# Attention in a decoder block: eight slots for a tile's statistics, four for its output rows

## The diff under test

Statistics get eight slots in place of four and output rows four in place of two. There are four semaphores for landed stores, one for each slot of the output rows, in place of two. VectorE therefore waits for the stores of tile t-8 before it writes the statistics of tile t (before: t-4), and ScalarE for those of tile t-4 before it copies the output rows of tile t (before: t-2). PSUM buffers, order of instructions on each engine, loads and stores are as they were.

```diff
+    OUTS, STATS = 4, 8
...
-        stats = st.sb("stats", [P, 4, 2, HEADS])
+        stats = st.sb("stats", [P, STATS, 2, HEADS])
...
-        o_sb = st.sb("o_sb", [P, 2, AW])
+        o_sb = st.sb("o_sb", [P, OUTS, AW])
...
-        stored = [st.sem("stored0"), st.sem("stored1")]
+        stored = [st.sem(f"stored{r}") for r in range(OUTS)]
...
-                    if c == 0 and t >= 4:
-                        dve.wait_ge(stored[t % 2], 32 * (t // 2 - 1))
+                    if c == 0 and t >= STATS:
+                        dve.wait_ge(stored[t % OUTS], 32 * ((t - STATS) // OUTS + 1))
...
-                    if t >= 2:
-                        act.wait_ge(stored[t % 2], 32 * (t // 2))
-                    act.activation(o_sb[:, t % 2, :], o_ps[:, t % 2, :], ACT.Copy).then_inc(o_copied, 1)
+                    if t >= OUTS:
+                        act.wait_ge(stored[t % OUTS], 32 * (t // OUTS))
+                    act.activation(o_sb[:, t % OUTS, :], o_ps[:, t % 2, :], ACT.Copy).then_inc(o_copied, 1)
...
-                    sp.dma_start(o_dram[b][tokens(dil, m), :], o_sb[:, t % 2, :]).then_inc(stored[t % 2], 16)
+                    sp.dma_start(o_dram[b][tokens(dil, m), :], o_sb[:, t % OUTS, :]).then_inc(stored[t % OUTS], 16)
...
-                for u in range(2):
-                    sp.wait_ge(stored[u], 32 * (len(tiles) // 2))
+                for u in range(OUTS):
+                    sp.wait_ge(stored[u], 32 * (len(tiles) // OUTS))
```

More of the change, by code:

```diff
@@ L598, in lowest @@
                                                         in1=bias[:, b % 2, h, (2 - blocks) * P:], scale=1.0, scalar=3e38,
-                                                        op0=ALU.add, op1=ALU.min, accum_out=stats[:, t % 4, 0, h:h + 1])
+                                                        op0=ALU.add, op1=ALU.min, accum_out=stats[:, t % STATS, 0, h:h + 1])
                     last.then_inc(sm_ready, 1)
@@ L629, in exponentials @@
                         row = probs[:, n % PROBS, half, 0:blocks * P]
-                        last = act.activation(row, row, ACT.Exp, scale=-1.0, bias=stats[:, t % 4, 0, h:h + 1],
-                                              accum_out=stats[:, t % 4, 1, h:h + 1])
+                        last = act.activation(row, row, ACT.Exp, scale=-1.0, bias=stats[:, t % STATS, 0, h:h + 1],
+                                              accum_out=stats[:, t % STATS, 1, h:h + 1])
                     last.then_inc(p_ready, 1)
@@ L667, in store @@
                     sp.wait_ge(o_copied, t + 1)
-                    sp.dma_start(o_dram[b][tokens(dil, m), :], o_sb[:, t % 2, :]).then_inc(stored[t % 2], 16)
-                    sp.dma_start(stats_dram[b][tokens(dil, m), :], stats[:, t % 4, :, :].rearrange("p a h -> p (a h)"))\
-                        .then_inc(stored[t % 2], 16)
+                    sp.dma_start(o_dram[b][tokens(dil, m), :], o_sb[:, t % OUTS, :]).then_inc(stored[t % OUTS], 16)
+                    sp.dma_start(stats_dram[b][tokens(dil, m), :], stats[:, t % STATS, :, :].rearrange("p a h -> p (a h)"))\
+                        .then_inc(stored[t % OUTS], 16)
                 for g in range(RING):
```

## The computation

```python
def dilated_branch(q, k, v, slopes, window, dil):
    ...
    s = jnp.einsum('bhrnqd,bhrnkd->bhrnqk', qb, kk) * (hd ** -0.5)
    s = s - slopes[...] * (dist * dil)
    s = jnp.where(valid, s, NEG_INF)
    lse = jax.nn.logsumexp(s, axis=-1)
    p = jnp.exp(s - lse[..., None])
    o = jnp.einsum('bhrnqk,bhrnkd->bhrnqd', p, vv)
    return o, lse          # merged over the branches, weighted by softmax(lse)
```

## Baseline

| | us |
|---|---|
| time, median of 3 runs (lowest to highest) | 3363.84 (3349.46 to 3367.56) |
| the profiled execution: its own time | 3364.83 |
| its span in the trace | 3362.9 |
| TensorE busy | 2946.9 (88%) |
| VectorE busy | 1699.0 (51%) |
| ScalarE busy | 1400.0 (42%) |
| mean granted TensorE clock | 0.932 of full |

### One profiled run, no edit

The page is one execution under the profiler, slowest core; times in us unless marked ns, Lnnn a source line. Parts: engine busy times, 40 slices in busy tenths (PEclk is TensorE's granted clock), DMA queues, the critical chain, the costliest instruction groups (busy, mean ns, idle before and its releaser), DMA issues. The chain is left out here.

```text
span 3362.9 us, 53674 instructions
## 1 busy us (share of the span) xinstructions
PE 2946.9 (88%) x14990; PEld 2448.9 (73%) x14991; DVE 1699.0 (51%) x3049; ACT 1400.0 (42%) x2164; POOL 1000.2 (30%) x1232
## 2 busy tenths in 40 slices
PE   7899969996995699747869999999999999999980
PEld 6777758985883477536658888888887878888870
DVE  3212257655771344556645555555565555555536
ACT  2112246653330344421124545555565555555532
POOL 1000000000220011327624444444444445444434
PEclk9999989966997899968989999999999999999995
DMA  3233264434653221253467788888888888888746
GB/s 126 83 119 149 114 232 150 152 118 147 192 185 122 85 69 69 94 172 88 101 236 224 225 226 259 238 248 245 243 267 263 241 251 249 239 242 244 225 100 217
DMA packets 197607, 609.66 MB, mean 181 GB/s; under 512 B 34761, under 2 KB 67018, under 8 KB 167810
## 3 DMA queue, kind: packets, MB, share of 16 engines
q1 hardware_dynamic: 131890, 378.88, 32.3%
q0 software_dynamic: 55312, 186.49, 23.2%
q10 hardware_dynamic: 10304, 42.99, 3.3%
HBM read 437.88 MB, written 170.39 MB: 181 GB/s over the span
## 5 line engine op out<-in xcount | busy, mean ns | idle before, releaser
L101 PE MATMUL exp_gu<-exp_gu_hi,exp_xt_hi 128*128 x1280 | 514.5, 402 | 6.5 <-DVE exp_gu_lo L2227 5.4
L103 PE MATMUL exp_gu<-exp_gu_hi,exp_xt_lo 128*128 x1280 | 501.4, 392 | 0.0
L102 PE MATMUL exp_gu<-exp_gu_lo,exp_xt_hi 128*128 x1280 | 499.3, 390 | 0.0
L2227 DVE TENSOR_TENSOR exp_gu_lo<-exp_raw_gu,exp_gu_hi (+1 forms) x128 | 293.6, 2295 | 165.7 <-ACT exp_gu_hi L2165 165.7
L2293 POOL TENSOR_TENSOR exp_gate_tile<-exp_gate_tile 128x1 f32<-128x1 f32 x160 | 90.1, 563 | 777.5 <-DMA acc<-exp_out,exp_put_rows 563.8
L2294 POOL DMA_INDIRECT acc<-exp_out,exp_put_rows x160 | 272.4, 1702 | 31.6 <-issue 23.5
L101 PEld LDWEIGHTS exp_gu<-exp_gu_hi,exp_xt_hi 128*128 128x128 f32 x1280 | 242.5, 189 | 51.8 <-issue 7.1
L101 PE MATMUL exp_y<-exp_dn_hi,exp_ht_hi 128*128 x640 | 265.7, 415 | 16.1 <-ACT exp_out L2189 12.8
L103 PEld LDWEIGHTS exp_gu<-exp_gu_hi,exp_xt_lo 128*128 128x128 f32 x1280 | 240.7, 188 | 52.5
L102 PEld LDWEIGHTS exp_gu<-exp_gu_lo,exp_xt_hi 128*128 128x128 f32 x1280 | 241.4, 189 | 45.3
L2237 DVE TENSOR_TENSOR exp_xt_lo<-exp_tp,exp_xt_hi 128x1024 fp32r<-128x1024 f32 x161 | 197.2, 1225 | 115.7 <-ACT exp_xt_hi L2176 115.3
(11 more groups left out here) (325 smaller groups left out, 6335.5 us busy)
## 6 DMA issues: line engine op xcount, KB each, us to landing
exp_raw_gu<-in_exp_gate SPq DMA_DIRECT2D x64, 1024.0 KB
exp_raw_gu<-in_exp_up SPq DMA_DIRECT2D x64, 1024.0 KB
exp_raw_dn<-in_exp_down SPq DMA_DIRECT2D x64, 1024.0 KB, 11.8
qt<-proj_out ACTq DMA_DIRECT2D x12, 1024.0 KB, 6.1
kt<-proj_out ACTq DMA_DIRECT2D x12, 1024.0 KB, 6.0
attn_q_t<-qt SPq DMA_DIRECT2D x12, 1024.0 KB, 5.8
attn_k_t<-kt SPq DMA_DIRECT2D x12, 1024.0 KB, 8.3
attn_v_t<-v SPq DMA_DIRECT2D x12, 1024.0 KB, 10.3
```

The source lines that it names most:

```text
L101: pe.matmul(out, a_hi, b_hi, start=first, stop=False)
L102: pe.matmul(out, a_hi, b_lo, start=False, stop=False)
L103: return pe.matmul(out, a_lo, b_hi, start=False, stop=last)
L2227: dve.tensor_tensor(by_chunk(gu_lo, s, part), raw_chunk(s, part), f32(by_chunk(gu_hi, s, part)), ALU.subtract).then_inc(gu_cut, 1)
```

## Measured

Faster: a run takes 1.0% less time than it did.

The changed kernel takes 3331.76 us, the median of 7 runs (3328.32 to 3334.07), against 3367.56 us for the kernel before in the same session (7 runs, 3349.46 to 3376.53). The ratio is 0.990, with a 95% interval of 0.987 to 0.992. The profiled execution's span went from 3362.9 to 3328.4 us, which is 34.5 us less.

A forecast was written before the change was run, and what follows sets the result against it. The prediction took most of attention to be bound by TensorE. Waits of 6.3 us less about 1, plus 32 us of slow clock, made some 37 us off 3364: 3328 us, 8 in 10 between 3319 and 3361.

The forecast's parts named there:

- Two waits on stores go, and no new one comes: In attention, VectorE's two waits for stores of statistics, 6.3 us in all, should go and no new wait come.
- Four tiles of 4.51 us are too short a cover for the statistics, and four slots of output rows cover six tiles, some 27 us: At attention's one-block tiles, four tiles of 4.51 us cover statistics too briefly; output rows get 27 us against 9 to 11.
- The waits are worth 6.3 us less about 1: In attention, removing VectorE's two waits saves 6.3 us, less about 1 us that TensorE would have lost anyway.
- The slow clock is worth 11.3 tiles of 2.87 us, 32 us: From 703.36 to 787.10 us in attention, full in place of half clock saves 2.87 us on each of 11.3 tiles, 32 us.
- The clock will hold through sixteen one-block tiles: TensorE's clock stays full through attention's 16 one-block tiles, some 72 us; if it falls all the same, near 3358 us.
- The sum of 37 us, to 3328 us: Whole kernel: removed waits and avoided slow clock together save some 37 us, 1.1% of 3364, giving 3328 us.

## Looking back

### Why the prediction was right, and by which of its terms

The main cause of the 35.8 us between the medians (3367.56 to 3331.76) is TensorE's clock in the third branch of attention. In the kernel before, VectorE waited 3.2 us for a store of statistics at tile 36, the fifth of the branch's sixteen tiles with one block of keys; TensorE stood still for 2.49 us, and from 703.36 to 787.10 us it was granted half of its clock (1.2 in place of 2.4 GHz), so that a tile took 7.38 us in place of 4.51. After the change the wait is gone, the clock is full to the end of the branch, and the branch, from the last copy of the one before to its own last copy, takes 68.4 us in place of 104.3. That it is the clock and not the wait for the store was shown twice. Twenty VectorE operations into an unused buffer, put ahead of tile 36's statistics in the changed kernel, made TensorE stand still for 4.00 us with no store waited for; its clock was 0.50 from 702 to 786 us, and the kernel took 3363.95 us, nearly as long as before the change. Six dense matmuls added behind that idle time brought the clock back within 7.01 us and the time to 3337.94 us. Which idle time takes the clock, and which does not, stays open: in the kernel before, 2.21 us at the first of the two waits left it at 1.00.

Point by point:

- *Two waits on stores go, and no new one comes.* So it was; no engine waits for a store in the second or third branch any more, though a store still took up to 11.0 us to land.
- *Four tiles of 4.51 us are too short a cover for the statistics, and four slots of output rows cover six tiles, some 27 us.* The outcome came, but this working was wrong. Four tiles of 4.51 us are 18 us, more than any landing. The statistics had far less: VectorE writes them early in a tile, and their store is issued only behind the copy of the tile's output rows. At the wait at tile 36 in the kernel before, VectorE was free to write at 698.84 us (it went on at 702.03 after waiting 3.19), only 6.0 us after the store of tile 32 was issued at 692.82; it had to wait until 9.2 us after that issue. The first wait was alike, 6.0 us from 581.30 to 587.32, and fell at a tile with two blocks of keys (tile 20) behind four with one. With eight slots the distance is 24.7 us in the changed kernel, from 689.03 to 713.74. Output rows are copied at the end of a tile and stored right behind the copy, so their four slots give a little less than four tiles and not six: 17.4 us, from the issue at 688.64 to the copy at 706.06. Both are longer than the longest landing, so the outcome was the forecast one.
- *The waits are worth 6.3 us less about 1.* This term was mis-sized. The first wait, in the second branch, was worth 2.0 us (the lead over the kernel before grows from 1.8 to 3.8 us across it), and the idle time of TensorE at the second is 2.49 us: 4.5 us in place of 5.3. VectorE's waits were longer than TensorE's, which still had queued work in each case: 3.1 and 3.2 us of the one stand beside 2.21 and 2.49 us of the other.
- *The slow clock is worth 11.3 tiles of 2.87 us, 32 us.* The third branch became 35.9 us shorter; less the 2.49 us of idle time this leaves 33.4 us for the clock. The step held.
- *The clock will hold through sixteen one-block tiles.* It did, 71 us at 1.00. This was the open condition, for which the trace of before had only the first four or five such tiles.
- *The sum of 37 us, to 3328 us.* Within attention 37.9 to 38.2 us were saved (39.7 at its end, less the 1.5 to 1.8 us that the profiled execution was ahead earlier). Of this the later stages kept less: the span is 34.5 us shorter. Up to the experts 11 us of the lead are lost, and 5.8 us won back within them. The change does not touch these stages. Why they differ was not tried, and a pair of executions can't tell.
- *What the prediction did not separate* is which slots do it. With the eight slots of statistics alone the kernel took 3330.64 us; with the four slots of output rows alone 3366.82 us, no different from before. In the run with the statistics' slots alone ScalarE's copies of output rows waited 0.66 and 1.80 us for stores, and TensorE stood still for 0.18 us.

The Trainium skill tells in "TensorE: Matmul & The Clock Gate", section "HAM oscillation — how this bites in real kernels", of a kernel in which waits for data between groups of matmuls make TensorE's clock fall again and again. The trace agrees for one such fall: in the kernel before 2.49 us of idle time stand just ahead of the fall at 703.36 us, and in the changed kernel, without them, the clock stays at 1.00.

### What to carry to other kernels

Look for what stands behind a stall of TensorE: the row of waits had 3.2 us, and the granted clock in the windows after it held another 33 us. Whether a ring has slots enough is read from the issue of the store that empties a slot to the next write into it, in the stretch where the tiles are shortest, against the longest landing. Slots times the time of a tile overstate it: four slots of 4.51 us make 18 us, and the statistics had 6.0. The longest landings, 9 to 11 us against 2.1 us in the median of the output rows' stores, were seen where stores were queued behind 1 MB loads. Of several rings widened together, each is to be tried alone: one of the two here did nothing.

### What the runs showed of the hardware that was not expected

- The length of a short idle time alone did not tell whether TensorE's clock fell. In the traces it fell behind 1.43, 2.30, 2.40, 2.49 and 4.00 us, and stayed at 1.00 behind 1.78, 1.83 and 2.21 us. One kernel had both outcomes, by its times: with nine VectorE operations into an unused buffer ahead of tile 36's statistics, four of ten executions took 3319 to 3334 us and six 3362 to 3375 us, at mean clocks of 0.942 to 0.944 and 0.929 to 0.931; the 1.78 us are from a trace of the faster group. With twenty such operations, and 4.00 us in the trace, all ten took 3356 us or more.
- How long the clock stayed down differed, with the work that followed and also under the same work. Among two-block tiles it was back some 13 us after the fall; among one-block tiles it stayed down for 84 us in two traces, but came back after about 7 and about 24 us in another, that of the kernel with only the output rows' slots added; dense matmuls brought it back within their 7.01 us. TensorE's busy column read full in all of these stretches, so it did not tell whether the clock would rise.
- Work that is thrown away made a kernel faster, 3337.94 against 3363.95 us, since it gave the clock back to the tiles behind it.
